# Scores of twelve sides and 18 ranked rows moved into the query stage, spreads from tile 22 on

## The chip, the cores and the metric

One core of one Trainium2 chip (trn2) runs the whole kernel, one launch. The metric is the device time in microseconds of that core, median of several executions. TensorE (PE), VectorE (DVE), ScalarE (ACT), GpSimd (POOL) and SyncE (SP) each work through their own instruction list in order and meet at semaphores.

## The reference, cut to what matters

The network is a hybrid mixer block with a PEER feed-forward part, then a second block. The change touches the PEER part alone, for 512 tokens (four blocks of 128), 8 heads with two sides each, 128 keys a side:

```python
def peer_ffn(h, w_q, sub_keys, u_tab, v_tab):
    ...
    q = (hb @ w_q).reshape(n, PEER_HEADS, 2, PEER_HALF)
    s = jnp.einsum('nhid,hikd->nhik', q, sub_keys).astype(jnp.float32)
    s_top, i_top = lax.top_k(s, PEER_TOPK)
    cand = s_top[:, :, 0, :, None] + s_top[:, :, 1, None, :]
    ...
    best, pos = lax.top_k(cand.reshape(n, PEER_HEADS, PEER_TOPK * PEER_TOPK), PEER_TOPK)
    w = jax.nn.softmax(best, axis=-1)
    u = jnp.take(u_tab, idx, axis=0)
    act = jax.nn.gelu(jnp.einsum('nhkd,nd->nhk', u, hb).astype(jnp.float32))
    out = jnp.einsum('nhk,nhkd->nd', w * act, jnp.take(v_tab, idx, axis=0))
```

There are 16 384 experts (128 x 128) of width 1024, and each token picks 16 for each head.

## The kernel before, in words

**Query stage** (`queries_phase`). PE forms q in 16 tiles, one for each side (head, half), each 24 matmuls of 512 columns (`product3`, lines 285 to 287: a high and a low part of both operands). DVE makes the low half of each weight tile (line 1729) and evicts q (line 1734); ACT makes the high half (line 1696). POOL has no tile work here.

**Experts stage** (`experts_phase`). Three of the four token blocks (b = 1, 2, 3; 384 tokens) are computed densely: the *first product* multiplies all 128 tiles of the u table (24 matmuls of 384 columns a tile) with the tokens, the *second product* does so with the v table. Block 0 is computed sparsely: POOL gathers the chosen rows of u (`gather`, line 2128), DVE takes one dot product for each of 128 rows (`dot`, line 2172).

In the first product, for tile t: ACT copies the raw weights to the high half (`high_part`, line 2045), POOL subtracts it for the low half (line 2146) and then issues the gathers that the list `GATHER_AT` gives for t. From tile `TAIL` on DVE makes the low half (line 2311). PE waits for the low half, ACT evicts (line 2070).

**Routing.** For each block b the scores of the 16 sides are multiplied on PE (`score`, line 1933, 16 matmuls of 128 x 128 in float32), copied over q by ACT (`scores_copy`, line 2032), and ranked on DVE (`route_scores`: five steps a row, lines 2188 to 2200). `route_choice` (lines 2216 to 2268) ranks the sums of the two sides and forms rows, columns and weights; its softmax is an Exp on ACT (line 2059), placed at the tile that `EXP_AT` names for the block. `settle` lets DVE take a dot between steps. Block 0's scores are multiplied ahead of tile 0, those of blocks 1 to 3 behind tiles 0, 1 and 2, and three small tables (lines 1980 to 1982) behind tile 3; DVE waits for the tables before `route_choice(0)`.

**Spreading.** The dense blocks' weights are put in a matrix by one-hot vectors: DVE builds them (`one_hots`, lines 2278 and 2281), PE multiplies (`spread`, line 1943, four matmuls of 128 x 128), ACT copies out (line 2054), 96 units in six groups of 16. `SPREAD_AT` gives the tile of each unit: groups start at tiles 30, 42, 56, 68, 83 and 95 and take five tiles each. Ahead of a block's first group PE transposes that block's choice (`turn`, line 1955) inside the tile before, behind the fifth of its eight chunks; for block 1 that is tile 29. `turn` waits until `route_choice(b)` has ended. After each group SP stores the finished half to DRAM in eight pieces (`store_part`).

**Order.** A gather that reuses a slot waits on POOL for the dot that read the slot last. It is issued in POOL's list behind the low half of tile t and ahead of that of tile t + 1. A late dot so holds back a low half, and that holds PE. `GATHER_AT`, `DOT_AT`, `EXP_AT` and `SPREAD_AT` are written out by hand.

Of the kernel before, what the change touches and what calls it, by code (L numbers as in the profile page):

```python
# [25 lines left out]
U32 = mybir.dt.uint32  # L26
# [4 lines left out]
P = 128  # L31
# [676 lines left out]
def ssd_phase(k, name, following, d, h, ln_mix, pre, hn, low, w_xbc, conv, skip, dt, bias, a_log, acum, e_acum, to_end, e_total, e_total_m, y, spare,  # L708
# [873 lines left out]
SCORE_STEPS = 5 * (2 * PEER_HEADS + PEER_HEADS) + 25  # L1582
HALF = 64
PER = 4
DENSE = SEQ - P
# [14 lines left out]
GATHER_AT = (  # L1600
# [16 lines left out]
def queries_phase(k, name, following, h, weight, w_q, pre, hb, q, normed, sq, total, turned):  # L1617
# [12 lines left out]
    FIRST_WEIGHTS = {1: 0, 3: 1}  # L1630
    (eps_set, x_high, x_low, high_done, low_done, product, squared, added, square_sum, root, recip, spread, spread_out, evicted,
# [4 lines left out]
    with ExitStack() as ctx:  # L1636
# [4 lines left out]
        with nc.Block() as block:  # L1641
# [14 lines left out]
            def _(pe):  # L1656
                keep_running(k, 0, 3)
                for m in range(TILES):
# [21 lines left out]
                pe.wait_ge(scaled, KD)  # L1680
                for c in range(KD):
# [3 lines left out]
            def _(act):  # L1685
# [15 lines left out]

                for c in range(KD):
# [20 lines left out]
            def _(dve):  # L1723
                def weight_low(m):
                    if m < 1:
# [4 lines left out]
                                            ).then_inc(low_done, 1)  # L1730

# [26 lines left out]
                for m in range(4, TILES + 2):  # L1758
                    if m < TILES:
                        weight_low(m)  # L1760
                    if m == TILES + 1:
                        k.split_low(dve)
                    evict(m - 2)
                    if 4 <= m < 4 + KD:
                        c = m - 4
                        nc.vector.scalar_tensor_tensor(normed[:, c, :], h[:, c, :], weight[:, c:c + 1], r_all[:], ALU.mult, ALU.mult
                                                       ).then_inc(scaled, 1)
                    if 6 <= m < 6 + KD:
# [4 lines left out]
                                                ).then_inc(hb_low, 1)  # L1773

# [33 lines left out]
def experts_phase(k, name, following, q, out, keys, hb, u, v, u_rows, by_token, gathered, early, w_dram, ws, es, keys_loaded):  # L1808
# [2293 lines left out]
```

## Time and profile before

| what | value |
|---|---|
| median of 3 runs | 2788.98 us (2787.38 to 2792.43) |
| the profiled execution | 2787.02 us, span 2785.2 us |
| PE busy | 2717.4 us, 98% of the span |
| DVE busy | 1929.9 us, 69% |
| ACT busy | 1030.8 us, 37% |
| POOL busy | 621.7 us, 22% |
| mean granted TensorE clock | 0.993 |
| query stage, experts stage | from about 857 us, from about 949 us |

Times in the rows are microseconds from the start of the span. A row of a timeline gives the start, the duration, engine, line, operation and operands; the bracket gives idle time of the engine just before it and what ended it. Matmuls overlap, so the distance between two starts is what one costs. A matmul of 384 columns starts 0.17 us after the one before it when the clock is full, 0.32 us when it is half.

### The profile page before, as it was taken

How to read it: one execution, taken by the hardware profiler on the slowest of the kernel's cores; microseconds unless marked ns; L12 is line 12 of the kernel's file. 1: busy time of each engine (PE TensorE's matmuls, PEld its weight loads, DVE VectorE, ACT ScalarE, POOL GpSimd, SP SyncE). 2: the span in 40 equal slices, each digit the busy share in tenths (PEclk: the TensorE clock that was granted, in tenths of full speed). 3: DMA queues.
4: the chain of work that ended last, by engine and by line, in shares of the span. 5: the costliest groups of instructions: out<-in, count | busy, mean ns of one | idle time of the engine just before them, and what ended most of it. 6: DMA issues, size and time to landing. Idle time of an engine off the chain costs nothing. (4 is left out here: it accounts for less than half of the span.)

```text
span 2785.2 us, 41401 instructions
## 1 busy us (share of the span) xinstructions
PE 2717.4 (98%) x15226; PEld 2352.7 (84%) x15226; DVE 1929.9 (69%) x3331; ACT 1030.8 (37%) x1505; POOL 621.7 (22%) x436
## 2 busy tenths in 40 slices
PE   8999999999999999999999999999999999999998
PEld 7887788898887898999999988888887777788887
DVE  7676563434545579999968778888888655588843
ACT  6433343223333343444444333333334434332222
POOL 4333100000000166566664322222220000100000
PEclk9999999999999999999999999999999999999999
DMA  3111222211223267899999999999996211223332
GB/s 131 46 54 54 76 96 79 82 39 61 94 96 106 91 198 260 252 292 293 292 285 353 363 323 345 346 346 348 343 345 216 64 51 61 68 99 99 99 89 78
DMA packets 254581, 488.27 MB, mean 175 GB/s; under 512 B 102737, under 2 KB 160209, under 8 KB 253666
## 3 DMA queue, kind: packets, MB, share of 16 engines
q1 hardware_dynamic: 199138, 326.88, 35.8%
q0 software_dynamic: 36864, 134.23, 13.2%
q10 hardware_dynamic: 18432, 25.17, 2.6%
q8 instruction: 96, 1.57, 0.2%
q14 instruction: 51, 0.42, 0.0%
HBM read 437.97 MB, written 48.23 MB: 175 GB/s over the span
## 5 line engine op out<-in xcount | busy, mean ns | idle before, releaser
L285 PE MATMUL banks<-weights_high,experts_third 128*128 128x512 f32 x768 | 298.8, 389 | 1.0 <-DVE experts_third L2335 1.0
L287 PE MATMUL banks<-weights_high,experts_third 128*128 128x512 f32 x768 | 298.8, 389 | 0.0
L286 PE MATMUL banks<-weights_low,experts_third 128*128 128x512 f32 x768 | 298.8, 389 | 0.0
L2146 POOL TENSOR_TENSOR weights_low<-weights_raw,weights_high 128x1024 fp32r<-128x1024 f32 x66 | 158.2, 2396 | 468.8 <-ACT weights_high L2045 468.6
L285 PE MATMUL banks<-hn_high,weights_high 128*128 128x264 f32 (+1 forms) x736 | 253.5, 344 | 4.4 <-DVEq L2698 1.7
L2102 ACT ACTIVATE weights_high<-weights_raw 128x1024 fp32r<-128x1024 f32 x128 | 135.8, 1061 | 328.7 <-PE banks L287 328.7
L285 PE MATMUL banks<-hb_high,weights_high 128*128 128x384 f32 x688 | 238.1, 346 | 9.2 <-POOL weights_low L2146 9.2
L286 PE MATMUL banks<-hn_low,weights_high 128*128 128x264 f32 (+1 forms) x736 | 246.8, 335 | 0.0
L287 PE MATMUL banks<-hn_high,weights_low 128*128 128x264 f32 (+1 forms) x736 | 245.6, 334 | 0.0
L287 PE MATMUL banks<-hb_high,weights_low 128*128 128x384 f32 x688 | 231.3, 336 | 0.0
L286 PE MATMUL banks<-hb_low,weights_high 128*128 128x384 f32 x688 | 231.2, 336 | 0.0
L2332 DVE TENSOR_TENSOR weights_low<-weights_raw,weights_high 128x1024 fp32r<-128x1024 f32 x128 | 156.9, 1226 | 82.9 <-ACT weights_high L2102 65.4
L2136 POOL DMA_INDIRECT rows_ring<-in_v,experts_row_i x96 | 102.8, 1070 | 304.9 <-DVE shared L2345 272.2
L285 PEld LDWEIGHTS banks<-weights_high,experts_third 128*128 128x128 f32 x768 | 144.1, 188 | 31.3 <-DVE weights_low L2332 1.4
L287 PEld LDWEIGHTS banks<-weights_high,experts_third 128*128 128x128 f32 x768 | 144.1, 188 | 30.0
L286 PEld LDWEIGHTS banks<-weights_low,experts_third 128*128 128x128 f32 x768 | 144.1, 188 | 29.9
L285 PEld LDWEIGHTS banks<-hn_high,weights_high 128*128 128x128 f32 x736 | 140.3, 191 | 26.7 <-issue 4.7
L286 PEld LDWEIGHTS banks<-hn_low,weights_high 128*128 128x128 f32 x736 | 140.4, 191 | 16.5 <-issue 3.1
L287 PEld LDWEIGHTS banks<-hn_high,weights_low 128*128 128x128 f32 x736 | 140.2, 190 | 14.0
L3698 ACT ACTIVATE weights_high<-weights_raw 128x1024 fp32r<-128x1024 f32 (+1 forms) x66 | 68.5, 1037 | 220.2 <-PE banks L287 217.5
L3773 DVE TENSOR_TENSOR weights_low<-weights_raw,weights_high 128x1024 fp32r<-128x1024 f32 (+1 forms) x66 | 79.5, 1204 | 97.3 <-ACT weights_high L3698 97.3
L285 PE MATMUL banks<-ffn_high,weights_high 128*128 128x512 f32 x352 | 138.7, 394 | 4.1 <-DVE ffn_low L3778 4.0
(579 smaller groups left out, 7084.3 us busy)
## 6 DMA issues: line engine op xcount, KB each, us to landing
weights_raw<-in_u SPq DMA_DIRECT2D x128, 512.0 KB, 3.4
weights_raw<-in_v SPq DMA_DIRECT2D x128, 512.0 KB
early_experts<-experts_A ACTq DMA_DIRECT2D x128, 192.0 KB
shared<-early_experts SPq DMA_DIRECT2D x128, 192.0 KB
weights_raw<-in_w_up SPq DMA_DIRECT2D x44, 512.0 KB, 3.4
expert_weights<-shared SPq DMA_DIRECT2D x40, 512.0 KB
shared<-expert_weights SPq DMA_DIRECT2D x128, 160.0 KB
weights_raw<-in_w_xbc SPq DMA_DIRECT2D x24, 512.0 KB, 3.4
```

What stands on the lines that cost most here:

```text
L285: nc.tensor.matmul(to, w[0], x[0], start=start, stop=False)
L286: nc.tensor.matmul(to, w[0], x[1], start=False, stop=False)
L287: return nc.tensor.matmul(to, w[1], x[0], start=False, stop=stop)
L2102: nc.scalar.activation(high[:, r % 2, :], raw[:, r, :], ACT.Copy).then_inc(v_high, 1)
L2136: nc.gpsimd.indirect_dma_start(gathered[g % ROW_SLOTS_V], None, v, bass.IndirectOffsetOnAxis(ap=row_i[:, g:g + 1], axis=0)).then_inc(vrows ...
L2146: nc.gpsimd.tensor_tensor(u_places[t % 3][1], raw[:, t % RING, :], u_places[t % 3][0].bitcast(F32), ALU.subtract).then_inc(u_low, 1)
L2332: nc.vector.tensor_tensor(low[:, r % 2, :], raw[:, r, :], high[:, r % 2, :].bitcast(F32), ALU.subtract).then_inc(v_low, 1)
L3698: nc.scalar.activation(weight(0, m)[:, 0:width(m)], raw[:, m % RING, 0:width(m)], ACT.Copy).then_inc(high_done, 1)
L3773: nc.vector.tensor_tensor(weight(1, m)[:, 0:width(m)], raw[:, m % RING, 0:width(m)], weight(0, m)[:, 0:width(m)].bitcast(F32), ALU.subtrac ...
```

## The change

1. In the query stage PE multiplies the scores of sides 0 to 11 (all four blocks, four matmuls a side) in the middle of tiles 3 to 14, into two spare banks. ACT copies each over q one tile later, and DVE ranks row r of the blocks that `RANKED_EARLY` names: all 12 rows of block 0 and rows 6 to 11 of block 1, so 18 rows with five steps each.
2. The experts stage begins with the scores of the four sides left (16 matmuls, one copy). Blocks 0 and 1 rank 4 and 10 rows there, blocks 2 and 3 all 16. The tables come behind tile 0.
3. `EXP_AT` goes from (13, 27, 50, 76) to (8, 19, 42, 68). The spread groups begin at 22, 34, 48, 60, 75 and 87, and so `TAIL` falls from 100 to 92. `DOT_AT` and `GATHER_AT` begin 5 tiles earlier, are 8 earlier from about entry 18 to 83, and the difference falls to 1 at the last.
4. `top` and `idx` have two buffers each, taken in turn by block, and live with `ranks` (three semaphores) outside of both stages.

```diff
+RANKED_EARLY = (tuple(range(0, 12)), tuple(range(6, 12)), (), ())
+SIDES_EARLY = 12
-EXP_AT = (13, 27, 50, 76)
-SPREAD_AT = [start + min(i // 3, 4) for start in (30, 42, 56, 68, 83, 95) for i in range(HALF // PER)]
+EXP_AT = (8, 19, 42, 68)
+SPREAD_AT = [start + min(i // 3, 4) for start in (22, 34, 48, 60, 75, 87) for i in range(HALF // PER)]
...
 DOT_AT = (
-    18, 18, 19, 20, 21, 22, 23, 24, 24, 25, 26, 27, 28, 29, 30, 31, 32, 33, 34, 35, 36, 37, 38, 39,
+    13, 13, 14, 15, 16, 17, 18, 18, 18, 19, 20, 20, 21, 22, 22, 23, 24, 25, 26, 27, 28, 29, 30, 31,
...
 GATHER_AT = (
-    16, 16, 16, 17, 18, 21, 21, 22, 23, 23, 23, 24, 25, 26, 27, 27, 28, 29, 30, 31, 32, 33, 34, 35,
+    11, 11, 11, 12, 13, 16, 16, 17, 18, 18, 18, 18, 19, 20, 20, 20, 21, 22, 22, 23, 24, 25, 26, 27,
...
# queries_phase, tensor
+                def score(r):
+
+                    if r == 0:
+                        pe.wait_ge(*keys_loaded)
+                    pe.wait_ge(evicted, r + 1)
+                    if r >= 2:
+                        pe.wait_ge(scores_out, r - 1)
+                    for b in range(NB):
+                        last = nc.tensor.matmul(B[:, SCORES + r % 2, b * P:(b + 1) * P], q[:, b, r, :], keys[:, r, :], start=True, stop=True)
+                    last.then_inc(scored, 1)
...
+                        if c == 3 and 0 <= m - 3 < SIDES_EARLY:
+                            score(m - 3)
# queries_phase, scalar
+                    if 0 <= m - 4 < SIDES_EARLY:
+                        scores_copy(m - 4)
# queries_phase, vector
+                    r = m - 5
+                    rows = [b for b in range(NB) if r in RANKED_EARLY[b]]
+                    if rows:
+                        dve.wait_ge(scores_out, r + 1)
+                    for b in rows:
+                        rank(nc.vector.max(top[b][:, r, 0:8], q[:, b, r, :]))
                     evict(m - 2)
+                    ranked()
...
# experts_phase
-                pe.wait_ge(*keys_loaded)
-                score(0)
+                score_rest()
...
-                    if 1 <= t + 1 < NB:
-                        score(t + 1)
-                    if t == NB - 1:
-                        pe.wait_ge(scores_out, NB)
+                    if t == 0:
+                        pe.wait_ge(scores_out, SIDES_EARLY + 1)
```

## Rows read from the trace of the kernel before

**Rows 1.** The page, part 1: busy time, share of span, instructions.
```profile
PE 2717.4 (98%) x15226; PEld 2352.7 (84%) x15226; DVE 1929.9 (69%) x3331; ACT 1030.8 (37%) x1505; POOL 621.7 (22%) x436
```

**Rows 2.** Waits of PE, 850 to 2050: total us, times, longest.
```profile
PE banks L285 <- POOL weights_low L2146: 9.2, 4, 5.8
PE banks L285 <- POOL experts_third L2146: 2.8, 2, 1.8
```

**Rows 3.** Timeline of PE: tiles 27 and 28 start; last slow matmuls; turn; first spread.
```profile
1077.01 0.33 PE L285 MATMUL banks<-hb_high,weights_high 128*128 128x384 f32 x1
...
1087.18 0.69 PE L285 MATMUL banks<-hb_high,weights_high 128*128 128x384 f32 x1 [5.85 <-POOL weights_low L2146]
...
1092.46 0.52 PE L286 MATMUL banks<-hb_low,weights_high 128*128 128x384 f32 x1
1092.78 0.52 PE L287 MATMUL banks<-hb_high,weights_low 128*128 128x384 f32 x1
...
1096.79 0.50 PE L1955 MATMUL banks<-consts,experts_picked 128*128 128x128 f32 x3
...
1100.86 1.16 PE L1943 MATMUL banks<-experts_hots 128*128 128x128 f32 x8 [0.94 <-DVE experts_hots L2281]
```

**Rows 4.** Timeline of PE: tile 21 starts, its sixth chunk, tile 22 starts.
```profile
1052.05 0.33 PE L285 MATMUL banks<-hb_high,weights_high 128*128 128x384 f32 x1
...
1054.65 0.33 PE L285 MATMUL banks<-hb_high,weights_high 128*128 128x384 f32 x1
...
1056.21 0.33 PE L285 MATMUL banks<-hb_high,weights_high 128*128 128x384 f32 x1
```

**Rows 5.** Windows: length, busy of PE, PEld, DVE, ACT, POOL; PEclk, DMA share, GB/s.
```profile
1080.00:1090.00 10.00, 4.15 (x17) 3.83 (x16) 9.85 (x10) 3.48 (x4) 4.65 (x4) 0.82 0.56 176
```

**Rows 6.** Timeline of POOL: pass at the first held step; gather 15; low half 28.
```profile
996.11 2.40 POOL L2146 TENSOR_TENSOR weights_low<-weights_raw,weights_high 128x1024 fp32r<-128x1024 f32 x1 [1.76 <-ACT weights_high L2045]
...
1083.82 0.94 POOL L2128 DMA_INDIRECT shared<-in_u_rows,experts_row_i  x1 [2.38 <-DVE experts_dots L2172]
1084.78 2.35 POOL L2146 TENSOR_TENSOR weights_low<-weights_raw,weights_high 128x1024 fp32r<-128x1024 f32 x1
```

**Rows 7.** Timeline of DVE: block 0 ranks, waits for tables and Exp, block 1.
```profile
955.51 3.19 DVE L2188 MAX8 experts_top<-shared 128x8 f32<-128x128 f32 x16 [6.31 <-ACT shared L2032]
...
975.01 0.28 DVE L2200 FIND_INDEX8 experts_idx<-experts_top,shared 128x8 uint32<-128x128 f32 x1
981.42 0.43 DVE L2216 CAST banks<-experts_idx 128x256 f32<-128x256 uint32 x1 [6.13 <-PE banks L1982]
...
1021.49 0.29 DVE L2264 TENSOR_REDUCE experts_total<-experts_picked 128x8 f32<-128x128 f32 x1 [7.70 <-ACT experts_picked L2059]
...
1025.35 3.18 DVE L2188 MAX8 experts_top<-shared 128x8 f32<-128x128 f32 x16
```

**Rows 8.** Waits of ACT, 980 to 1600.
```profile
ACT weights_high L2045 <- DMA weights_raw<-in_u: 37.3, 16, 5.5
ACT experts_third L2045 <- DMA weights_raw<-in_u: 25.4, 8, 5.9
```

**Rows 9.** Timeline of ACT: evictions of tiles 1 and 2, behind their scores' copies.
```profile
965.38 0.49 ACT L2070 ACTIVATE experts_A<-banks 128x384 f32<-128x384 f32 x1 [1.33 <-PE banks L287]
...
973.12 0.49 ACT L2070 ACTIVATE experts_A<-banks 128x384 f32<-128x384 f32 x1 [1.33 <-PE banks L287]
```

**Rows 10.** Timeline of DVE in the query stage: two tiles' first steps.
```profile
895.25 1.23 DVE L1729 TENSOR_TENSOR weights_low<-weights_raw,weights_high 128x1024 fp32r<-128x1024 f32 x1 [2.35 <-ACT weights_high L1696]
...
900.69 1.23 DVE L1729 TENSOR_TENSOR weights_low<-weights_raw,weights_high 128x1024 fp32r<-128x1024 f32 x1 [2.35 <-ACT weights_high L1696]
```

**Rows 11.** The same timeline: two steps held, then one of them not held.
```profile
996.25 2.33 DVE L2243 TENSOR_SCALAR experts_parts<-experts_partsf 128x128 uint32<-128x128 f32 x1
...
1050.02 3.76 DVE L2220 TENSOR_TENSOR experts_wide<-experts_top 128x256 f32<-128x256 f32 x4
...
1216.52 0.23 DVE L2243 TENSOR_SCALAR experts_parts<-experts_partsf 128x128 uint32<-128x128 f32 x1
```

More of the change, by code:

```diff
@@ L1579, in _ @@
                 add_skip(G - 1, NB - 1)
-SCORE_STEPS = 5 * (2 * PEER_HEADS + PEER_HEADS) + 25
+RANKED_EARLY = (tuple(range(0, 12)), tuple(range(6, 12)), (), ())
+SIDES_EARLY = 12
+EARLY_STEPS = 5 * sum(len(r) for r in RANKED_EARLY)
+ROWS_LEFT = [[r for r in range(2 * PEER_HEADS) if r not in early] for early in RANKED_EARLY]
+STEPS_TO = [EARLY_STEPS + sum(5 * (len(ROWS_LEFT[i]) + PEER_HEADS) + 25 for i in range(b)) for b in range(NB + 1)]
 HALF = 64
 PER = 4
+LOW = -3.0e38
 DENSE = SEQ - P
 STORED = DENSE - HALF
-EXP_AT = (13, 27, 50, 76)
-SPREAD_AT = [start + min(i // 3, 4) for start in (30, 42, 56, 68, 83, 95) for i in range(HALF // PER)]
+EXP_AT = (8, 19, 42, 68)
+SPREAD_AT = [start + min(i // 3, 4) for start in (22, 34, 48, 60, 75, 87) for i in range(HALF // PER)]
 TAIL = SPREAD_AT[-1] + 1
@@ L1614, with queries_phase @@
 STORE_AFTER = (4, 5, 5, 6, 7, 7, 8, 9)
-def queries_phase(k, name, following, h, weight, w_q, pre, hb, q, normed, sq, total, turned):
+def queries_phase(k, name, following, h, weight, w_q, pre, hb, q, normed, sq, total, turned, keys, keys_loaded, ranks, top, idx):
     nc = k.nc
@@ L1630, in queries_phase @@
     FIRST_WEIGHTS = {1: 0, 3: 1}
+    SCORES = 6
+    scored, scores_out, steps = ranks
     (eps_set, x_high, x_low, high_done, low_done, product, squared, added, square_sum, root, recip, spread, spread_out, evicted,
@@ L1730, in weight_low, with rank, ranked @@
                                             ).then_inc(low_done, 1)
+                done = [0]
+                def rank(ins):
+                    ins.then_inc(steps, 1)
+                    done[0] += 1
+                def ranked():
+                    if done[0]:
+                        dve.wait_ge(steps, done[0])
                 def evict(m):
@@ L1762, in _ @@
                         k.split_low(dve)
+                    r = m - 5
[4 more added lines that the diff above has]
+                        rank(nc.vector.max(top[b][:, r, 0:8], q[:, b, r, :]))
                     evict(m - 2)
+                    ranked()
+                    for b in rows:
+                        rank(nc.vector.max_index(idx[b][:, r, 0:8], top[b][:, r, 0:8], q[:, b, r, :]))
                     if 4 <= m < 4 + KD:
@@ L1767, in _ @@
                                                        ).then_inc(scaled, 1)
+                    ranked()
+                    for b in rows:
+                        rank(nc.vector.match_replace(q[:, b, r, :], top[b][:, r, 0:8], q[:, b, r, :], LOW))
                     if 6 <= m < 6 + KD:
@@ L1773, in _ @@
                                                 ).then_inc(hb_low, 1)
+                    ranked()
+                    for b in rows:
+                        rank(nc.vector.max(top[b][:, r, 8:16], q[:, b, r, :]))
+                    ranked()
+                    for b in rows:
+                        rank(nc.vector.max_index(idx[b][:, r, 8:16], top[b][:, r, 8:16], q[:, b, r, :]))
+                assert done[0] == EARLY_STEPS
 def begin_load_phase(k, name, pairs):
@@ L1805, in block_begun, with experts_phase @@
     return groups[0] // (HALF // PER * 2) + 1 if groups and groups[0] % (HALF // PER * 2) == 0 else 0
-def experts_phase(k, name, following, q, out, keys, hb, u, v, u_rows, by_token, gathered, early, w_dram, ws, es, keys_loaded):
+def experts_phase(k, name, following, q, out, keys, hb, u, v, u_rows, by_token, gathered, early, w_dram, ws, es, ranks, tops, idxs):
     nc = k.nc
@@ L1927, in _, with score_rest @@
             def _(pe):
-                def score(b):
-                    if b:
-                        pe.wait_ge(scores_out, b)
-                    for r in range(SIDES):
-                        last = nc.tensor.matmul(B[:, 2 + r // 4, (r % 4) * KEYS:(r % 4 + 1) * KEYS], q[:, b, r, :],
-                                                keys[:, r, :], start=True, stop=True)
+                def score_rest():
+                    for r in range(SIDES_EARLY, SIDES):
+                        for b in range(NB):
+                            last = nc.tensor.matmul(B[:, 2 + r - SIDES_EARLY, b * P:(b + 1) * P], q[:, b, r, :], keys[:, r, :],
+                                                    start=True, stop=True)
                     last.then_inc(scored, 1)
@@ L2073, in _ @@
                 high_part(0)
-                scores_copy(0)
+                scores_copy()
                 high_part(1)
@@ L2126, in gather @@
                     elif block > 0:
-                        pool.wait_ge(steps, block * SCORE_STEPS + 5 * SIDES)
+                        pool.wait_ge(steps, STEPS_TO[block] + 5 * len(ROWS_LEFT[block]))
                     nc.gpsimd.indirect_dma_start(gathered[slot], None, u_rows,
@@ L2157, in _ @@
             def _(dve):
-                done = [0]
+                done = [EARLY_STEPS]
                 def step(ins):
@@ L4034, in first_experts @@
         keys_loaded = begin_load_phase(k, "load2", [(keys, d["keys"])])
+        ranks = k.sems("routing", "scored scores_out steps")
+        tops = [sb(f"top{i}", [P, 2 * PEER_HEADS, TOPK]) for i in range(2)]
+        idxs = [ctx.enter_context(nc.sbuf_tensor(f"idx{i}", [P, 2 * PEER_HEADS, TOPK], U32)) for i in range(2)]
         with ExitStack() as inner:
```

56 lines of the change are left out of this document (30 added, 26 removed), and 20 rows, old and new, of tables (DOT_AT, GATHER_AT).

## The prediction

> **What bounds the kernel now.** I read the page's busy times first: PE works in 98% of the span [rows 1]. So the only thing that a change of order can win or lose is PE's idle time, or its clock. The change leaves PE's matmuls as they are in number and shape. The second view is PE's waits over the query and experts stages: the most and the longest are for low halves from POOL, up to 5.8 us [rows 2]. The third is the timeline around that wait. Tile 27 starts at 1077.01 and tile 28 at 1087.18, behind 5.85 us of idleness [rows 3], where an undisturbed tile takes 4.16 us (1056.21 less 1052.05) [rows 4]. What would have been: three tiles of 4.16, 0.37 for the turn inside the third, then six matmuls (1.04) to the first spread, so 1077.01 + 12.48 + 0.37 + 1.04 = 1090.9. It started at 1100.86, 10.0 us late. Part of the loss is clock: the window that holds the wait has a granted clock of 0.82 [rows 5], and matmuls start 0.32 us apart up to 1092.78, 6 us behind the wait [rows 3], where the full clock has them 0.17 apart (15 in 2.60) [rows 4].
>
> What made PE wait stands one step back, on POOL: low half 28 was issued at 1084.78 right behind gather 15, which had waited 2.38 us for a dot [rows 6], and gather 14, which had waited before it. The dots come from DVE, which takes them in its list between the steps of `route_choice(1)`. So **DVE's routing of block 1 is what is late**, and the reader is to see in DVE's timeline where it lost its time: it waited 6.31 us for block 0's scores, 6.13 for the tables and 7.70 for the Exp [rows 7]. The other stalls of the first product, the rest of [rows 2] with the late starts that a wait leaves in its tile, I put at 10 to 12 us together; they stand where ACT waits for raw weights from the DMA queues, 62.7 us in all [rows 8], behind the stores of the spread halves, or at the change to the tail.
>
> **The change, part by part.**
>
> *PE's scores.* A tile with a score block takes 7.74 us (973.12 less 965.38) [rows 9], a plain one 4.16 [rows 4]: 16 score matmuls cost 3.58, four cost 0.89. Twelve sides add 12 x 0.89 = 10.7 us to the query stage, and the three score blocks of 3.58 leave the tiles 0 to 2: 10.7 us. The tables move from tile 3 to tile 0. The sum is zero, and from tile 4 on every undisturbed tile starts when it did. Twelve interruptions in place of three could add 0 to 1 us; I take 0.
>
> *DVE, ACT in the query stage.* A query tile takes 5.44 us now (900.69 less 895.25) and DVE waits 2.35 us in each [rows 10]; with the scores it will take 6.3, so 3.2 us are free. One row costs 1.2 us, worked out below, and its five steps each wait for the last: about 2.5 us for one row, 3.5 for two. In one tile (m = 11, which still has all the old work) two rows overrun by some 0.3 us. The cover is DVE's lead: it ends a low half some 4 us before PE needs it. The copies of 512 columns stand behind the next weight's high half on ACT and end before it is wanted again. Cost zero; if the cover failed it would be 0.3 us a tile for a few tiles.
>
> *Ahead of `route_choice(0)`.* DVE ranks 16 rows from 955.51 to 975.29, 1.2 us a row (two MAX8 of 0.20, three other steps of 0.26), then waits for the tables until 981.42 [rows 7]. After: the copy comes 10.7 us later, at 966.2; four rows take 4 x 1.19 + 5 x 0.15 = 5.5, so it ends at 971.7; the tables behind tile 0 are there by 969. Lead won: 981.42 less 971.7 = **9.7 us**.
>
> *The Exp.* It now stands at tile 13, and DVE waited 7.70 us for it [rows 7]. At tile 8 it is done at about 1000.5, while DVE asks for it at about 1004. Lead won: **7.7 us**. Block 1's Exp at tile 19 (from 1043.7) comes after its input and well before it is wanted: nothing.
>
> *Six rows of block 1.* 6 x 1.19 = **7.1 us**. The dots in between stay twelve. Their rows are gathered 5 tiles (20.8 us) earlier, and the first dot waits 1 to 2 us for its row, as now.
>
> *Sum for DVE:* 9.7 + 7.7 + 7.1 = 24.5 us. The turn of block 1 came at 1096.79 [rows 3], so it would come at 1072.3.
>
> *What is asked of DVE.* The turn moves from tile 29 to tile 21, 8 x 4.16 = 33.3 us earlier. Undisturbed, PE reaches it at 1054.65 [rows 4]. **The deadline moves further (33.3) than the work (24.5).** That is the step on which the forecast rests.
>
> *Held steps.* Some DVE steps last until a POOL pass ends: line 2243 takes 2.33 us from 996.25, while POOL works from 996.11 to 998.51, and 0.23 at 1216.52 with POOL idle [rows 11, 6]; the four adds at 1050.02 take 3.76 [rows 11] against 1.03 in block 2. In block 0 three steps were held (6.2 us in excess), in block 1 four (9.8). Laying the moved steps over POOL's rhythm (a pass of 2.4 us in every 4.16), I find about the same three in block 0 with 0.6 us less, and three or four in block 1 with 1.3 to 3.5 less. The bounds are 16 us less (none held) and some 5 more (two others caught). I take 2.8 less, as the moved phases say: the turn at **1069.5**. Row steps (MAX8 and its kin) were never held.
>
> The Trainium skill (GPSIMD Engine Reference, Key points) says that GpSimd shares its SBUF interfaces with VectorE and contends with instructions that have two SBUF inputs or run in a two-port mode. Hanging by that rule, the trace agrees (2.33 against 0.23 us). What the rule would allow is that every such step in reach is caught; it is the upper end of the bound, near 1075.
>
> *What PE does in the meantime.* Gathers 13, 14 and 15 now stand behind low half 20, and number 15 waits for dot 8, which ended just ahead of 1083.82 [rows 6] and will end at about 1056.9 (24.5 less, and 2.1 of the held steps). So low half 21 is late, and tile 21 starts at about 1060.5 in place of 1052.05: 8.5 us, the old wait in a new place. At half clock it comes to the turn at about 1065.5 and waits 4 us there. From the turn to the first spread are 15 matmuls and the transposes, 3.0 us at full clock; at half clock 15 x (0.32 - 0.17) = 2.2 more. I take 1.8 of these, since the clock stayed low for 6 us behind the wait of 5.85 [rows 3]. First spread at 1069.5 + 4.8 = 1074.3, undisturbed at 1056.21 + 0.37 + 1.04 = 1057.6: **16.7 us late, against 10.0 before. Net +6.7 us.**
>
> *Behind the first spread.* All six groups, the Exps, the dots and the gathers from entry 18 to 83 move by the same 8 tiles, and the number of dots between groups is the same (25, 31, 39, 44, 50, 56, 64, 69, 75 and 81 at the groups' starts and ends, before and after). One dot (1.14 us) falls behind the first spread now; DVE has 1.9 us to spare in that group. The stores and the loads they hold up move along: the 10 to 12 us stay, with 3 either way. The tail is eight tiles longer, and DVE takes eight more low halves of 1.15 us with a third of its time free. The wait at the second product's start comes from the last tile's eviction and does not move. Zero.
>
> **The rivals.**
> 1. *The clash is mild.* The moved steps fall between POOL's passes, as for block 2, where nearly none is held. Then 16 us go, the turn comes at 1056.3, the first spread about 2 us late, and the kernel gains 8: 2781. For it: block 2. Against: POOL works 58% of the time there, as it did when seven steps were caught. With half of that gain it is even with before.
> 2. *The DMA stalls melt* in their new places: the 10 to 12 us fall by up to 6 while the first wait grows by 6.7: 2789. For it: the gathers' spread in the end is thinner. Against: around the stores nothing changes relative to the others.
> 3. *More is caught and the clock stays low* through both waits: turn at 1075, first spread at 1080, 22 us late: +12, 2801.
> 4. *The lead comes wholly through.* If DVE's lateness were not what PE waits for (say gathers waited for rows to land), the earlier lists would remove the 10 us: 2779. The rows speak against it, since POOL's waits end with dots [rows 6]. The other way round, the ranking in the query stage might hold the low halves: it decides from 4 us a tile on, and I reckon 0.3.
>
> **How the numbers follow.** The profiled execution took 2787.0 us and the median is 2.0 above it; I add to the median: 2789.0 + 6.7 = 2795.7, less some rounding to the mild side: **2795 us**. The forecast has 0.62 and by itself spans 2791 to 2799 (turn at 1066 to 1072.5). Rival 3 has 0.13, rival 1 with its even half 0.13, rivals 2 and 4 together 0.12. A measurement of this kernel tells about 0.2%, 5.6 us, from no change. Slower by more than that: 0.42 of the forecast's share and rival 3, 0.55. Within: 0.20 of the forecast and half of rivals 1 and 2, 0.32. Faster: 0.13. The range reaches from rival 2 less its noise to beyond rival 3: 2785 to 2803.
>
> **What would show it.** Right: the turn's transposes in tile 21 wait for DVE's last step of `route_choice(1)`, near 1069; `L285` waits 7 to 9 us for a low half at tile 21 with two gathers ahead of it waiting for dots; DVE has no wait for the Exp and none above 1 us for the tables; tile 4 starts at about 981; the later stalls stand eight tiles earlier. Wrong: a first spread before 1067, held steps fewer than three, or DVE the releaser of PE in the query stage.

## The result

Over eleven runs each, the changed kernel took 2793.83 us (median; 2786.37 to 2799.29) and the kernel before 2783.44 (2780.03 to 2792.43). The ratio is 1.0032, with an interval of 1.0022 to 1.0042: some 9 us slower. (The median of 2788.98 that the prediction started from was that of the first three of these runs of the kernel before, 5.5 us above the median of all eleven.) The profiled executions are closer together: 2790.9 us after, with a span of 2789.1, and 2787.0 before, with 2785.2. So the one profile of before lies 3.6 us above its median and that of after 2.9 below; what follows reads where time went inside the two profiles, 3.9 us apart, and leaves the size of the whole to the ratio.

PE's busy time is the same (page of the changed kernel, part 1; compare [rows 1]):

```profile
PE 2718.2 (97%) x15226; PEld 2353.1 (84%) x15226; DVE 1939.6 (70%) x3339; ACT 1032.9 (37%) x1514; POOL 600.6 (22%) x428
```

The waits of PE, 850 to 2050 (total us, times, longest), which answer to [rows 2]:

```profile
PE banks L285 <- POOL weights_low L2198: 14.3, 5, 9.9
PE banks L2012 <- DVE experts_picked L2323: 2.2, 1, 2.2
```

The wait of 5.8 for a low half has become one of 9.9, and a second one has joined it, at the turn. PE's timeline around them, which answers to [rows 3]: the first matmul of tile 21, the last one ahead of the turn, the turn's transposes, tile 22, the first spread:

```profile
1064.25 0.69 PE L285 MATMUL banks<-hb_high,weights_high 128*128 128x384 f32 x1 [9.92 <-POOL weights_low L2198]
...
1068.90 0.52 PE L287 MATMUL banks<-hb_high,weights_low 128*128 128x384 f32 x1
...
1071.63 0.55 PE L2012 MATMUL banks<-consts,experts_picked 128*128 128x128 f32 x3 [2.20 <-DVE experts_picked L2323]
...
1073.59 0.33 PE L285 MATMUL banks<-hb_high,weights_high 128*128 128x384 f32 x1
...
1074.63 1.16 PE L2002 MATMUL banks<-experts_hots 128*128 128x128 f32 x8
```

From 1064.25 to 1068.90 there are 15 matmuls, 0.32 to 0.33 us apart, where the full clock has 0.17 [rows 4]: the engine runs at 1.2 GHz of its two levels (1.2 and 2.4) behind the 9.9 us in which it stood still. After the second wait the distances are 0.17 again (1073.41, 1073.59). The window of the changed kernel that holds both waits (length, busy of PE, PEld, DVE, ACT, POOL, granted clock, DMA share, GB/s), beside 0.82 in [rows 5]:

```profile
1062.00:1072.00 10.00, 5.54 (x19) 5.04 (x19) 9.71 (x13) 0.00 (x0) 6.86 (x5) 0.61 0.59 173
```

POOL's timeline says why low half 21 was late, as [rows 6] did for low half 28: gather 14 waited 7.22 us for a dot of DVE and gather 15 another 2.40, and the low half stands behind both.

```profile
1057.55 0.94 POOL L2180 DMA_INDIRECT rows_ring<-in_u_rows,experts_row_i  x1 [7.22 <-DVE experts_dots L2224]
1060.88 0.94 POOL L2180 DMA_INDIRECT shared<-in_u_rows,experts_row_i  x1 [2.40 <-DVE experts_dots L2224]
1061.83 2.37 POOL L2198 TENSOR_TENSOR weights_low<-weights_raw,weights_high 128x1024 fp32r<-128x1024 f32 x1
```

And DVE's, to be held against [rows 7]: four rows of block 0 ranked in 5.9 us in place of 16 in 19.8, no wait for the tables, none for the Exp (1006.63), the first dot 1.01 behind its row, and the last step of `route_choice(1)` at 1071.28.

```profile
967.23 0.87 DVE L2240 MAX8 top<-shared 128x8 f32<-128x128 f32 x4 [6.31 <-ACT shared L2086]
973.13 0.43 DVE L2271 CAST banks<-idx 128x256 f32<-128x256 uint32 x1
...
1006.63 0.29 DVE L2319 TENSOR_REDUCE experts_total<-experts_picked 128x8 f32<-128x128 f32 x1
...
1016.03 1.22 DVE L2224 CUSTOM_DVE_ANT_0 rows_ring<-rows_ring,banks 128x1024 f32<-128x1024 f32 x1 [1.01 <-DMA rows_ring<-in_u_rows,experts_row_i]
...
1071.28 0.29 DVE L2323 TENSOR_TENSOR experts_picked<-experts_picked,experts_total 128x128 f32<-128x128 f32 x1
```

**Where the 3.9 us of the two profiles are.** The changed kernel was 0.8 us later already at the start of the query stage (858.9 against 858.1). Without that, the first spread came at 1073.8 where 1057.6 was undisturbed: 16.2 late, against 10.0 before, so +6.2. From the first spread to the start of the second product are 540.0 us in place of 509.3, 30.7 more where eight tiles would be 33.3: 2.6 back. Sum: 0.8 + 6.2 - 2.6 = +4.4 at the second product, +3.9 at the end.

### The profile page after: what moved, and what is told of

The parts are those of the page before. It is cut to its first block and busy times, and to the rows that moved or that the text cites. A ratio compares the mean times of both kernels' runs of the same rounds, so it can differ in the third digit from the quotient of the medians.

```text
span 2789.1 us, 41421 instructions
## 1 busy us (share of the span) xinstructions
PE 2718.2 (97%) x15226; PEld 2353.1 (84%) x15226; DVE 1939.6 (70%) x3339; ACT 1032.9 (37%) x1514; POOL 600.6 (22%) x428
## 5 line engine op out<-in xcount | busy, mean ns | idle before, releaser
L2198 POOL TENSOR_TENSOR weights_low<-weights_raw,weights_high 128x1024 fp32r<-128x1024 f32 x61 | 146.4, 2401 | 484.1 <-ACT weights_high L2099 483.9
L286 PEld LDWEIGHTS banks<-hn_low,weights_high 128*128 128x128 f32 x736 | 140.4, 191 | 16.6 <-issue 3.1
L285 PEld LDWEIGHTS banks<-hb_high,weights_high 128*128 128x128 f32 x688 | 130.1, 189 | 17.3 <-POOL weights_low L2198 16.1
```

What stands on the lines that cost most here:

```text
L285: nc.tensor.matmul(to, w[0], x[0], start=start, stop=False)
L286: nc.tensor.matmul(to, w[0], x[1], start=False, stop=False)
L2198: nc.gpsimd.tensor_tensor(u_places[t % 3][1], raw[:, t % RING, :], u_places[t % 3][0].bitcast(F32), ALU.subtract).then_inc(u_low, 1)
```

## The experiments

The figures of a tile's loss below are its length less 4.16 us and less its spread matmuls, from the starts of its first matmuls in the trace. The ratio is always to the kernel before.

**1. The Exp alone, in the kernel before.**

```diff
-EXP_AT = (13, 27, 50, 76)
+EXP_AT = (8, 27, 50, 76)
```

> The kernel before, with block 0's Exp at tile 8 in place of 13 and nothing else. Theory A (what PE loses at the first spread is how much later DVE ends the routing of block 1 than PE reaches the turn): DVE's 7.7 us wait for the Exp goes, the turn comes at about 1089 where PE reaches it at 1087.9, the first spread is about 2 us late in place of 10, and the kernel is 8 us faster (ratio 0.997). Theory B (the loss is made by the order of gathers and low halves on POOL, whatever DVE does): the lists of gathers and dots are unchanged, so the time is unchanged (ratio 1.000).

Measured: ratio 1.0003 [0.9994, 1.0013]. The gain didn't come. The number is that of theory B, but its reason is not that DVE doesn't count. DVE's timeline shows the lead won and lost again: no wait for the Exp, and then one of 11.12 us at the first dot, which has its row no sooner than before, since gather 0 still stands at tile 16:

```profile
1015.44 0.28 DVE L2264 TENSOR_REDUCE experts_total<-experts_picked 128x8 f32<-128x128 f32 x1
...
1036.29 1.22 DVE L2172 CUSTOM_DVE_ANT_0 rows_ring<-rows_ring,banks 128x1024 f32<-128x1024 f32 x1 [11.12 <-DMA rows_ring<-in_u_rows,experts_row_i]
```

In the kernel before that wait was 1.48, so it is 9.6 longer: the 7.7 of the Exp, and 2.0 of a step that was held in before and is not here.

```profile
1034.43 1.22 DVE L2172 CUSTOM_DVE_ANT_0 rows_ring<-rows_ring,banks 128x1024 f32<-128x1024 f32 x1 [1.48 <-DMA rows_ring<-in_u_rows,experts_row_i]
```

The turn stood at 1098.34 (1096.79 in before), in a profile that was 1.5 us late already at the start of the query stage: the turn has not moved.

**2. Early scores and ranks alone:** the changed kernel with the four lists of before.

```diff
-EXP_AT = (8, 19, 42, 68)
-SPREAD_AT = [... for start in (22, 34, 48, 60, 75, 87) ...]
+EXP_AT = (13, 27, 50, 76)
+SPREAD_AT = [... for start in (30, 42, 56, 68, 83, 95) ...]
```

(and `DOT_AT`, `GATHER_AT` of before)

> The changed kernel's early scores and early ranking of 18 rows, with all lists of the kernel before (Exp at 13, 27, 50, 76; spreads from 30; old dots and gathers). Theory A: the Exp at tile 13 still holds choice 0 to its old end, so DVE wins only the six rows of block 1, 7.1 us; the turn comes at about 1089.7, the first spread is 2 to 3 us late, and the kernel is 7 us faster than before (ratio 0.9975). Theory C (the early scores and ranks cost time themselves, by broken matmul runs or late low halves in the query stage): slower than A says by what they cost, and the query stage's PE shows waits for DVE.

Measured: 1.0007 [0.9998, 1.0016]. No gain either, but only a part of this lead is waited away. The early scores and tables should have brought 9.1 us and the six rows 7.1, 16.2 together. The wait for the Exp grew from 7.70 to 16.82, which takes the 9.1; the wait at the first dot grew from 1.48 to 3.97, 2.5 more. The rest, and a little more, went to steps held by POOL's passes: ten with 21.4 us up to the turn, against seven with 16.0 in before, 5.4 more. The last row is one of them, which was not held in before:

```profile
1023.58 0.29 DVE L2319 TENSOR_REDUCE experts_total<-experts_picked 128x8 f32<-128x128 f32 x1 [16.82 <-ACT experts_picked L2113]
...
1036.29 1.22 DVE L2224 CUSTOM_DVE_ANT_0 rows_ring<-rows_ring,banks 128x1024 f32<-128x1024 f32 x1 [3.97 <-DMA rows_ring<-in_u_rows,experts_row_i]
...
1069.51 2.88 DVE L2296 SCALAR_TENSOR_TENSOR experts_partsf<-experts_partsf,experts_wide 128x128 f32<-128x128 f32 x1
```

It also bounds the price of the query stage: theory C's cost doesn't show, and by the interval it is under some 4 us for twelve score blocks and 18 ranked rows.

**3. The lists alone:** the kernel before with all four lists of the changed kernel, the routing left as it was.

```diff
-EXP_AT = (13, 27, 50, 76)
-SPREAD_AT = [... for start in (30, 42, 56, 68, 83, 95) ...]
+EXP_AT = (8, 19, 42, 68)
+SPREAD_AT = [... for start in (22, 34, 48, 60, 75, 87) ...]
```

(and `DOT_AT`, `GATHER_AT` of the changed kernel)

> The kernel before with all four lists of the changed one (Exp from tile 8, spreads from 22, dots, gathers) and no early scores or ranks. Theory A: DVE wins the Exp's 7.7 us alone, so the turn comes at about 1089 where PE reaches it at 1054.7; with two spells of half clock the first spread is 34 to 39 us late in place of 10: 24 to 29 us slower than before (ratio 1.009 to 1.0105). Theory B: the same lists as in the changed kernel give the same loss, 4 to 9 us slower than before.

Measured: 1.0072 [1.0058, 1.0087], about 20 us; between the two expectations, nearer to the first. So the early ranks are worth some 11 us to the changed kernel (1.0072 to 1.0032), and moving the deadline costs more than that. PE waits at tile 11 already, since gather 0 stands there and its index isn't ready:

```profile
1015.97 1.13 POOL L2128 DMA_INDIRECT rows_ring<-in_u_rows,experts_row_i  x1 [8.72 <-DVE experts_row_i L2291]
```

and the tiles 11, 12, 20 and 21 lose 26.8 us. The turn came at 1079.53 where the expectation had 1089. Of these 9.5 us 7.7 are held steps: POOL's passes held only four of DVE's steps (8.3 us), where seven (16.0) were held in before; 1.5 are the wait at the first dot, which is gone. Why fewer were held there was not tested.

**4. Four tiles in place of eight:** the changed kernel with `SPREAD_AT`, `DOT_AT` and `GATHER_AT` of before less 4.

```diff
-EXP_AT = (8, 19, 42, 68)
-SPREAD_AT = [... for start in (22, 34, 48, 60, 75, 87) ...]
+EXP_AT = (8, 23, 46, 72)
+SPREAD_AT = [... for start in (26, 38, 52, 64, 79, 91) ...]
```

> The changed kernel with its early scores and ranks and the Exp of block 0 at tile 8, and the spreads, dots and gathers of the kernel before moved 4 tiles earlier in place of 8 (spreads from 26). Theory A: DVE ends the routing of block 1 at about 1071, PE reaches the turn at tile 25 at about 1071.5, so the first spread is at most 2 us late, and the kernel is 8 to 10 us faster than before and some 15 faster than the changed one (ratio 0.9968 to before). Theory C: slower than that by what the early ranks cost.

Measured: 0.9999 [0.999, 1.0008], where 0.9968 was expected. Less late than the changed kernel, but not ahead. DVE ended `route_choice(1)` at 1078.69, 7.1 us after the changed kernel, whose 1071 the expectation had taken over. Half of that is a wait: the first gathers stand at tile 12 here, and DVE waits 4.63 us for the first row in place of 1.01. The other half is held steps, 18.2 us in place of 14.8.

```profile
1019.62 1.22 DVE L2224 CUSTOM_DVE_ANT_0 rows_ring<-rows_ring,banks 128x1024 f32<-128x1024 f32 x1 [4.63 <-DMA rows_ring<-in_u_rows,experts_row_i]
...
1078.75 0.55 PE L2012 MATMUL banks<-consts,experts_picked 128*128 128x128 f32 x3 [0.81 <-DVE experts_picked L2323]
```

Experiments 1, 2 and 4 have one thing in common: a part of the lead, all of it in experiment 1, is waited away at the first gathered row. That the leads count when the first gathers move with them was the next thing to test. The held steps, which took the rest in 2 and 4, come and go with the lists.

**5. The changed kernel with the old deadline:** early ranks, Exps 0 and 1 and the first 13 gathers stay early; spreads, dots and the rest of the gathers go back to where they were before (gather 13 to tile 24, which was 26).

```diff
-EXP_AT = (8, 19, 42, 68)
-SPREAD_AT = [... for start in (22, 34, 48, 60, 75, 87) ...]
+EXP_AT = (8, 19, 50, 76)
+SPREAD_AT = [... for start in (30, 42, 56, 68, 83, 95) ...]
 GATHER_AT = (
-    11, 11, 11, 12, 13, 16, 16, 17, 18, 18, 18, 18, 19, 20, 20, ...
+    11, 11, 11, 12, 13, 16, 16, 17, 18, 18, 18, 18, 19, 24, 27, ...
```

> The changed kernel with its Exps 0 and 1 at tiles 8 and 19, its first 13 gathers at tiles 11 to 19, its early scores and ranks, but the spreads, the dots and all later gathers (and Exps 2, 3) back at the tiles of before. Theory A (DVE's routing of block 1 is the lateness; its lead must have the first gathers with it, and the deadline must stay): DVE ends route_choice(1) at 1069 to 1073, as in the changed kernel, while PE comes to the turn at about 1088; no wait at the turn, the first spread at 1091 to 1093, no wait of PE for a low half above 2 us between tiles 20 and 31, the stalls from tile 40 on as before (8 to 11 us): 9 to 10 us less than before, ratio 0.9962 to 0.9972. Theory B (a lead on DVE turns into another wait: the rows' slots, the queue of the stores, or a wait for a low half elsewhere in POOL's list): ratio 0.998 to 1.001, with a stall of over 5 us in some tile below 40.

Measured: 0.9971 [0.996, 0.9982], about 8 us faster than before, as expected. DVE ends the routing at 1067.4, takes two more dots, and then has nothing to do for 20.6 us: such a wait is what to look for when a deadline could be earlier.

```profile
1065.80 1.64 DVE L2323 TENSOR_TENSOR experts_picked<-experts_picked,experts_total 128x128 f32<-128x128 f32 x1
1091.10 1.23 DVE L2333 TENSOR_TENSOR experts_hots<-banks,experts_chosen 128x1024 f32<-128x1024 f32 x1 [20.60 <-ACT experts_chosen L2117]
```

The view of PE's waits from 1000 to 1130 is empty for this kernel; for before it has the 5.8 us and 0.9 at the first spread.

**6. The kernel before with two small edits:** Exp 0 at tile 8 and the first 13 gathers two tiles earlier.

```diff
-EXP_AT = (13, 27, 50, 76)
+EXP_AT = (8, 27, 50, 76)
 GATHER_AT = (
-    16, 16, 16, 17, 18, 21, 21, 22, 23, 23, 23, 24, 25, 26, ...
+    14, 14, 14, 15, 16, 19, 19, 20, 21, 21, 21, 22, 23, 26, ...
```

> The kernel before with Exp 0 at tile 8 and its first 13 gathers two tiles earlier each (14, 14, 14, 15, 16, 19, 19, 20, 21, 21, 21, 22, 23); nothing else. With the Exp alone DVE waited 11.1 us for the first row and the turn stood at 1098.3. Theory A: the wait at the first dot falls by the 8.3 us of two tiles to 2 to 4 us, the turn comes at 1089 to 1091, PE waits 1 to 3 us for it, the first spread is 1 to 3 us late: 7 to 8 us less than before, ratio 0.997 to 0.9978. Theory B (the gain needs the early ranks): ratio 0.999 or more, turn after 1094.

Measured: 2774.99 us, 0.9967 [0.9955, 0.9979]: the fastest kernel of this study (its interval overlaps with that of experiment 5), some 9 us below before and 18 below the changed one, and a little better than the expected 0.997 to 0.9978. The turn doesn't wait, where 1 to 3 us were expected, and the first spread is at 1091.53 where 1090.9 was undisturbed:

```profile
1087.88 0.49 PE L1955 MATMUL banks<-consts,experts_picked 128*128 128x128 f32 x3
...
1091.53 1.16 PE L1943 MATMUL banks<-experts_hots 128*128 128x128 f32 x8 [0.56 <-DVE experts_hots L2281]
```

So with the deadline at tile 30 the 10 us of the first spread were all that the early ranks could have won, and they are to be had without them.

**7. The gathers in front of low half 21 moved back:**

```diff
 GATHER_AT = (
-    ..., 19, 20, 20, 20, 21, 22, 22, 23, ...
+    ..., 19, 21, 21, 22, 22, 23, 23, 23, ...
```

> The changed kernel with gathers 13 to 18 moved from tiles 20 to 22 to tiles 21 to 23, so that none that waits for a dot stands ahead of low half 21. Theory A (the routing is late, the place of the wait is of no account): the 9.9 us wait for low half 21 is gone, PE waits 11 to 13 us at the turn, which stays at 1070 to 1073, the first spread at 1074 to 1077; ratio to before 1.002 to 1.004. Theory B (the gathers' place costs the time: the first wait and its slow clock come on top of the turn's): first spread before 1070, ratio 0.9985 to 1.001.

Measured: 1.0041 [1.0025, 1.0057]. The wait for low half 21 is gone and all of it stands at the turn:

```profile
1073.75 0.90 PE L2012 MATMUL banks<-consts,experts_picked 128*128 128x128 f32 x3 [16.49 <-DVE experts_picked L2323]
```

What ends the wait is DVE's last step, wherever PE stands when it waits. The 16.49 are above my 11 to 13 from both ends: PE comes there at 1057.3, and an eighth step of DVE was held (17.0 us in all), so that the turn is 2.1 later than in the changed kernel. The first spread came at 1078.28, 1.3 beyond the expectation and 3.7 later than in the changed kernel: here the matmuls behind the turn start 0.32 us apart up to 1077.01.

**8. POOL's passes cut short.**

```diff
-nc.gpsimd.tensor_tensor(u_places[t % 3][1], raw[:, t % RING, :], ...
+some = slice(0, 8) if 3 <= t <= 20 else slice(0, KD * P)
+nc.gpsimd.tensor_tensor(u_places[t % 3][1][:, some], raw[:, t % RING, some], ...
```

> The changed kernel in which POOL takes off only 8 of the columns of the low half in tiles 3 to 20, so that its passes there are short and the low halves of those tiles are not the right ones: this part of the computation is left out. Theory A (DVE's steps are held until a POOL pass ends, 14.7 us in all before the second turn): held steps 0 to 1 us, DVE ends route_choice(1) at 1057 to 1062, PE waits 0 to 3 us for it, first spread at 1058 to 1064; ratio to before 0.996 to 0.999. Theory B (the long steps are long by themselves or by something other than the passes): the same steps stay at 2 to 4 us, the last step at 1069 to 1072, ratio 1.002 to 1.004.

The low halves of the tiles 3 to 20 are left out but for 8 of their 1024 columns.

Measured: 1.0003 [0.9991, 1.0015], some 8 us less than the changed kernel. The mechanism is that of theory A and its turn of 1057 to 1062 came true, but its ratio of 0.996 to 0.999 did not: the first spread came at 1065.89, beyond the 1064 of the expectation. Not one step of DVE was held, against seven with 14.8 us in the changed kernel. The same two instructions, first in the changed kernel:

```profile
1027.32 3.24 DVE L2275 TENSOR_TENSOR experts_wide<-top 128x256 f32<-128x256 f32 x4
...
1042.86 2.97 DVE L2284 TENSOR_TENSOR experts_picked<-experts_best 128x128 f32<-128x128 f32 x1
```

and then in this one:

```profile
1002.31 0.29 DVE L2324 TENSOR_TENSOR experts_picked<-experts_picked,experts_total 128x128 f32<-128x128 f32 x1
1012.43 1.22 DVE L2225 CUSTOM_DVE_ANT_0 rows_ring<-rows_ring,banks 128x1024 f32<-128x1024 f32 x1 [4.19 <-DMA rows_ring<-in_u_rows,experts_row_i]
1023.72 1.03 DVE L2276 TENSOR_TENSOR experts_wide<-top 128x256 f32<-128x256 f32 x4
1037.05 0.29 DVE L2285 TENSOR_TENSOR experts_picked<-experts_best 128x128 f32<-128x128 f32 x1
```

The turn came at 1060.52 in place of 1071.63. Of these 11.1 us, 1.0 is an earlier start of the whole stage, and of the 14.8 us won 4.6 went into longer waits: 1.46 for the Exp, and 4.19 in place of 1.01 for the first row. 14.8 - 4.6 = 10.2, which closes the sum. PE still waited 4.4 us at the turn: even with no step held, a deadline at tile 21 is too early for this routing. The Trainium skill (GPSIMD Engine Reference, Key points) lets GpSimd contend with VectorE where an instruction has two SBUF inputs or runs in a two-port mode; the trace agrees as far as this run goes, which takes the passes away and with them every held step. Which of the two conditions a step met was not separated; a step that reads one tensor alone (the TENSOR_SCALAR at 1046.38 in the changed kernel, 2.92 us) is among the held ones.

**9. The deadline four tiles earlier, with the gathers early.** As experiment 4, but Exps 0 and 1 at tiles 8 and 19 and the first 13 gathers as in the changed kernel.

```diff
-EXP_AT = (8, 19, 42, 68)
-SPREAD_AT = [... for start in (22, 34, 48, 60, 75, 87) ...]
+EXP_AT = (8, 19, 46, 72)
+SPREAD_AT = [... for start in (26, 38, 52, 64, 79, 91) ...]
 GATHER_AT = (
-    11, 11, 11, 12, 13, 16, 16, 17, 18, 18, 18, 18, 19, 20, 20, ...
+    11, 11, 11, 12, 13, 16, 16, 17, 18, 18, 18, 18, 19, 22, 23, ...
```

> The changed kernel with its early scores, early ranks, Exps 0 and 1 at tiles 8 and 19 and its first 13 gathers at tiles 11 to 19, but the spreads from tile 26 (four tiles before 30), and the dots, later gathers and Exps 2 and 3 four tiles before those of before. Theory A (what counts is DVE's end of route_choice(1) against PE's arrival at the turn, here at 1070.5 to 1072 by the changed kernel and by the run with the deadline at 30, against 1071.5): PE waits 0 to 2 us at the turn, no low half is waited for over 3 us below tile 28, first spread 0 to 3 us late: ratio 0.9967 to 0.998. So 33.3 us of moved deadline are too many and 16.6 are not. Theory B (any earlier start costs by itself, by its gathers or its clock): ratio 0.999 or more.

Measured: 0.9985 [0.9976, 0.9994], on the right side, but only half of what was expected. DVE ended `route_choice(1)` near 1077 in place of 1071: ten steps were held, 20.9 us, against 14.8 in the changed kernel, which is the difference, and 11.3 in experiment 5, though block 0's four (7.2) were the same in all three. PE comes to the turn with 5.8 us lost in the tiles 23 to 26, behind gathers that wait for dots:

```profile
1060.75 0.96 POOL L2180 DMA_INDIRECT rows_ring<-in_u_rows,experts_row_i  x1 [2.57 <-DVE experts_dots L2224]
1064.08 0.94 POOL L2180 DMA_INDIRECT shared<-in_u_rows,experts_row_i  x1 [2.38 <-DVE experts_dots L2224]
```

PE's transposes at the turn:

```profile
1076.96 0.55 PE L2012 MATMUL banks<-consts,experts_picked 128*128 128x128 f32 x3 [0.79 <-DVE experts_picked L2323]
```

So with the deadline moved by 16.6 us half of the gain is left (the intervals of 0.9985 and 0.9971 still overlap), and with 33.3 it is a loss.

**10. The first 13 gathers alone, in the kernel before.** As experiment 6, with Exp 0 left at tile 13.

```diff
 GATHER_AT = (
-    16, 16, 16, 17, 18, 21, 21, 22, 23, 23, 23, 24, 25, 26, ...
+    14, 14, 14, 15, 16, 19, 19, 20, 21, 21, 21, 22, 23, 26, ...
```

> The kernel before with its first 13 gathers two tiles earlier and nothing else (Exp 0 stays at tile 13): the missing corner beside the Exp alone (1.0003) and both (0.9967). Theory A (each of the two holds up what the other would win): gather 0 waits on POOL for its index, which DVE has only at 1024 behind the Exp, and goes out 4 us earlier than before in place of 9; the low half behind it is late by about as much; the turn at 1092 to 1096, ratio 0.998 to 1.0005, and the Exp and the gathers together are worth more than the sum of each alone. Theory B (the gathers' place is all that counted): turn at 1088 to 1090, ratio 0.9975 or less.

Measured: 0.9979 [0.9971, 0.9988], a little better than the expectation's 0.998 to 1.0005 and not as good as both edits. The profiled execution was 3.5 us late at the start of the query stage; taken off, the turn is at 1092.7, inside the expectation, and gather 0 waited as expected:

```profile
1027.19 1.13 POOL L2128 DMA_INDIRECT rows_ring<-in_u_rows,experts_row_i  x1 [4.39 <-DVE experts_row_i L2291]
```

with 4.4 us lost by PE in tiles 14 and 15. The four corners are: neither 1, the Exp 1.0003, the gathers 0.9979, both 0.9967. Alone the Exp is worth nothing and beside the gathers 0.0012, some 3 us; the intervals of 0.9979 and 0.9967 overlap, so that second figure is weak.

**11. Small stores:** the changed kernel with each store of the spread halves cut to one key.

```diff
-r = slice(part * KEYS_PART, (part + 1) * KEYS_PART)
+r = slice(part * KEYS_PART, part * KEYS_PART + 1)
```

(and the second product's loads of them read row 0)

> The changed kernel in which each store of the spread halves writes only one key of its part, and the second product's loads of them read one row, so that most of the stored weights are left out and the second product is not the right one. Theory A (the stalls of 0.7 to 2.0 us a tile from tile 33 on, 6.8 us together to tile 48 and 1.1 at 92, are raw weights that queue behind the stores): tiles 33 to 48 lose under 1 us together, ACT's waits for DMA in the stretch of tiles 30 to 50 fall by half or more, the stalls at tiles 20, 21 and 23 stay at 15 to 17 us: ratio to before 0.9998 to 1.0015. Theory B (they come from something else, such as POOL's gathers or DVE's one_hots): the same stalls stand, ratio 1.002 to 1.004.

Measured: 1.0006 [0.9994, 1.0018]. ACT's waits for raw weights (44.3 and 14.9 us in the changed kernel, [rows 8] in before) are no longer in its list at all, the losses at tiles 33, 45 and 46 are gone, and those at 20, 21 and 23 stand at 16.2. But tile 47 now loses 3.5, since PE comes to the next turn before DVE, so that the tiles 33 to 48 still lose 4.1 us, where 6.6 were lost in the changed kernel and under 1 was expected:

```profile
PE banks L285 <- POOL weights_low L2198: 10.4, 2, 9.8
PE banks L2012 <- DVE experts_picked L2323: 4.3, 2, 2.2
```

So the stores are what makes the raw weights late, as the prediction read from [rows 8], but only some 2.5 us of PE's time hang on them alone: at tiles 45 to 48 the routing of block 2, late by 2 us, lies under them and takes their place. In the two profiles the second product starts 2.4 us earlier (1612.2, 1614.6), which is these 2.5. The medians are 7 us apart, with an uncertainty of about 4; the profile of the changed kernel lies 2.9 below its median and this one 1.6 above its own.

## Why the prediction was right, point by point

The time was forecast at 2795 us, the runs gave 2793.8. That the two are 1.2 us apart is in part luck: the forecast added 6.0 us to a median of three runs that lay 5.5 above the median of eleven, and the change cost 10.4 between the medians (8.9 by the ratio), so that a base too high made up for a change too small. What doesn't rest on luck is the direction, and the account of the first spread: net +6.7 us was forecast against the profile of before, and +6.2 was measured.

- **PE's scores, sum zero: off by 1.1 us.** Tile 4 started at 983.13, 982.3 without the 0.8 us of the earlier stages, against 981.24 before: just above the 0 to 1 that was allowed. Of these, 0.9 are lost in tiles 0 and 1: tile 0 takes 5.62 us with the tables behind it, where tile 3 took 4.83 before.
- **The query stage hides the ranks: right.** DVE waits 1.94 us for a weight in a tile with one row ranked, where it waited 2.35 [rows 10], and 0.78 in the worst of those with two; PE waits for no low half of a weight there.

```profile
905.16 1.23 DVE L1758 TENSOR_TENSOR weights_low<-weights_raw,weights_high 128x1024 fp32r<-128x1024 f32 x1 [1.94 <-ACT weights_high L1717]
...
930.54 1.23 DVE L1758 TENSOR_TENSOR weights_low<-weights_raw,weights_high 128x1024 fp32r<-128x1024 f32 x1 [0.78 <-ACT weights_high L1717]
```

- **The leads, 9.7 + 7.7 + 7.1: right.** `route_choice(0)` began at 973.13 against 981.42, which is 9.1 with the 0.8 taken off; the Exp wait of 7.7 is gone; the six rows give 7.1. With 1.2 less held and 0.5 less waited for the first row they make 25.6, and DVE's last step ended 25.9 earlier (1094.22 + 2.45 in before, 1071.28 + 0.29 after, and the 0.8).
- **But a condition of the leads was not worked out.** "Their rows are gathered 5 tiles earlier" stood there as a side remark. Experiment 1 shows that the Exp's lead hangs on it: without it 7.7 us were worth nothing. With the Exp left at tile 13, too, experiment 2 lost the 9.1 of the scores to it; of the six rows' 7.1 it lost 2.5 to the first row and the rest to held steps.
- **Held steps, 2.8 less: the term that was mis-sized.** Seven steps were held before with 16.0 us (6.2 and 9.8, as the prediction had them) and seven after with 14.8: 7.2 in block 0, where 0.6 less was forecast and 1.0 more came, and 7.6 in block 1, 2.2 less, inside the forecast's 1.3 to 3.5. So 1.2 less and not 2.8, and the turn at 1070.8 (without the 0.8) in place of 1069.5. The upper bound has a slip: "some 5 more" on a turn of 1072.3 is 1077.3 by the prediction's own sum, not 1075.
- **The two waits: right in place and sum, not in their shares.** Tile 21 was forecast to start at 1060.5, 8.5 us late, with a wait of 4 at the turn; it started at 1064.25, 11.4 late without the 0.8, behind a wait of 9.92, and the turn waited 2.20. The half clock was forecast to cost 1.8 of 2.2; it held for all 15 matmuls.
- **First spread 16.7 late: 16.2.** Forecast at 1074.3, measured at 1074.63, the 0.8 included.
- **Behind it zero with 3 either way: 2.6 less** in the profile. The losses from tile 33 on sum to 7.8 us, where before had 11.5 from tile 41 on; the 1.0 of tile 23 counts against it, which lies behind the first spread where the like of it lay ahead in before. What is gone are the losses of tile 79 (2.0) and of the change to the tail (1.3 at tile 99); why, no run asked. The others stand eight tiles earlier, as forecast. That is part of rival 2, which had put up to 6 there.
- **The rivals.** Rival 1 (the mild clash) asked for a turn at 1056.3: even with no pass at all (experiment 8) it came at 1060.5. Rival 3 (more is caught) didn't come in the changed kernel, but experiment 9 shows 20.9 us held from lists that differ little, so it was rightly given a place. Rival 4 (the lead comes wholly through) rested on DVE's lateness not being what PE waits for, and experiments 5 to 8 refute that; that a kernel with the old deadline gains as much as it said (8 to 9 us) is another matter.
- **The central step, that the deadline moved further (33.3) than the work (24.5): shown.** Deadline at 30, 26 and 22 with the same early ranks and early gathers: 0.9971, 0.9985 and 1.0032. The last is clear of the others by its interval.

## What to carry to other kernels

A hand-written list of due times is one chain: a lead won on an engine reaches no further than the next item in line, here the first gathered row, so move the whole chain up to the consumer. Ask how far the deadline moves before how much work is taken away; here the deadline should have stayed (experiment 5), and two small edits of the lists gave the same gain as the rewritten routing. And before work is moved to another stage, count the idle waits in front of the late step: 7.7 us of the 25 were a wait for an Exp that could simply be issued sooner. Last, take the base of a forecast from enough runs: the median of three lay 5.5 us above that of eleven, nearly as much as the change was forecast to cost.

## What the runs showed of the hardware that I had not expected

How many DVE steps a POOL pass holds depends finely on the lists. In the twelve kernels of this study that kept the passes it was from 8.3 us (four steps, experiment 3) to 21.4 (ten, experiment 2), and zero without passes. A step that needs 0.23 to 0.31 us takes 1.6 to 3.2 us then. In these twelve traces each of the 86 steps held by more than 0.4 us ended 0.08 to 0.16 us after a pass did. They are CAST, TENSOR_SCALAR, TENSOR_TENSOR and SCALAR_TENSOR_TENSOR steps; MAX8 rows and their kin are never among them. In the changed kernel 25 MAX8, 36 FIND_INDEX8 and 18 MATCH_REPLACE8 ran wholly inside passes ahead of the turn, and none took longer. Ten MAX8 rows and a TENSOR_REDUCE of the changed kernel, each with the pass that ran beside it:

```profile
1020.93 2.03 DVE L2249 MAX8 top<-shared 128x8 f32<-128x128 f32 x10
1021.24 2.42 POOL L2198 TENSOR_TENSOR experts_third<-weights_raw,experts_third 128x1024 fp32r<-128x1024 f32 x1
...
1067.63 2.38 POOL L2198 TENSOR_TENSOR weights_low<-weights_raw,weights_high 128x1024 fp32r<-128x1024 f32 x1
1069.64 0.28 DVE L2319 TENSOR_REDUCE experts_total<-experts_picked 128x8 f32<-128x128 f32 x1
```

A held step costs its excess only if DVE would not have waited afterwards: of the 14.8 us that experiment 8 removed, 4.6 came back as waits.
